# Queries, keys and values of all eight heads in products of 512 columns, with four weight tiles in use at once

## The reference, cut to the part that the change touches

The program is two transformer blocks of 1,024 tokens by 1,024 features in float32. The change touches the projection of the second block to queries, keys and values of eight heads of 64 (three matrices of 1,024 by 512), and the passing on of the Fourier branch's result.

## Time and profile before

| what | value |
|---|---|
| time, median of 3 runs | 2550.42 us (2550.31 to 2551.4) |
| the profiled execution: its own time, its span | 2550.93 us, 2549.1 us |
| granted TensorE clock, mean of the span | 0.999 |
| busy: PE, DVE, ACT | 99%, 71%, 48% |
| first matmul of the queries' first product starts at | 1454.31 us |
| the last tile of values is copied from PSUM by ScalarE (line 2266), start | 1601.73 us |
| idle of PE that the trace shows between these two | none |
| eight transposes of a tile of queries or keys (line 1103) | 0.87 to 0.98 us in the chain |

### The profile page before, as it was taken

The page is one execution under the profiler, slowest core; times in us unless marked ns, Lnnn a source line. Parts: engine busy times, 40 slices in busy tenths (PEclk is TensorE's granted clock), DMA queues, the critical chain, the costliest instruction groups (busy, mean ns, idle before and its releaser), DMA issues.

```text
span 2549.1 us, 41956 instructions
## 1 busy us (share of the span) xinstructions
PE 2526.7 (99%) x16772; PEld 2133.1 (84%) x16772; DVE 1818.3 (71%) x2568; ACT 1218.8 (48%) x1894; POOL 213.7 (8%) x253
## 2 busy tenths in 40 slices
PE   8999999999999999999999999999999999999999
PEld 7888888887888888888988899788887888888887
DVE  7555554559999979797874356788668777778563
ACT  6454444645444444356443223677635555554331
POOL 2232222300000000032000000000000000000000
PEclk9999999999999999999999999999999999999999
DMA  5212111235777799963433323321652444497763
GB/s 161 76 46 75 58 59 35 82 118 177 258 238 251 261 372 336 343 239 110 165 106 104 132 82 125 120 77 40 252 172 94 148 144 166 140 354 258 250 222 134
DMA packets 294769, 419.24 MB, mean 164 GB/s; under 512 B 16432, under 2 KB 163376, under 8 KB 293936
## 3 DMA queue, kind: packets, MB, share of 16 engines
q1 hardware_dynamic: 280320, 364.66, 41.6%
q0 software_dynamic: 14256, 51.91, 5.9%
HBM read 321.08 MB, written 95.42 MB: 163 GB/s over the span
## 4 chain that ended last, share of the span: by engine, by line
PE 78%; DVE 2%; ACT 2%; issue 1%; DVEq 0%; ACTq 0%
PE ps L1066 23%; PE ps L999 7%; PE ps L997 7%; PE ps L1001 7%; PE ps L779 2%; PE ps L781 2%; PE ps L783 2%; PE ps L669 2%; PE ps L653 2%; PE ps L656 2%; PE ps L1198 2%; PE ps L1200 2%; PE ps L1199 2%; PE ps L1239 1%; PE ps L1261 1%; PE ps L1081 1%
## 5 line engine op out<-in xcount | busy, mean ns | idle before, releaser
L997 PE MATMUL ps<-Bh,Ah 128*128 128x512 f32 x896 | 349.6, 390 | 1.4 <-ACT vb L1903 1.4
L999 PE MATMUL ps<-Bh,Al 128*128 128x512 f32 x896 | 348.8, 389 | 1.5 <-DVE Al L2574 1.5
L1001 PE MATMUL ps<-Bl,Ah 128*128 128x512 f32 x640 | 249.0, 389 | 0.0
L1925 ACT ACTIVATE ftr_h<-ftr_r 128x1024 fp32r<-128x1024 f32 x112 | 118.6, 1059 | 239.4 <-DMA ftr_r<-b_scratch 239.0
L779 PE MATMUL ps<-Whi,Hh 128*128 128x256 f32 x736 | 212.0, 288 | 0.0
L1066 PE MATMUL ps<-ftr_h,wgt_h 128*128 128x512 f32 x848 | 210.1, 390 | 0.0
L1066 PE MATMUL ps<-ftr_h,wgt_l 128*128 128x512 f32 x848 | 209.4, 389 | 0.0
L1066 PE MATMUL ps<-ftr_l,wgt_h 128*128 128x512 f32 x848 | 209.4, 389 | 0.0
L781 PE MATMUL ps<-Wlo,Hh 128*128 128x256 f32 x736 | 208.1, 283 | 0.0
L783 PE MATMUL ps<-Whi,Hl 128*128 128x256 f32 x736 | 208.0, 283 | 0.0
L999 PEld LDWEIGHTS ps<-Bh,Al 128*128 128x128 f32 x896 | 168.2, 188 | 37.6 <-DVE Al L2574 2.4
(11 more groups left out here) (418 smaller groups left out, 5648.9 us busy)
## 6 DMA issues: line engine op xcount, KB each, us to landing
b_scratch<-qb SPq DMA_DIRECT2D x224, 256.0 KB, 3.0
wgt_r<-in_m_w SPq DMA_DIRECT2D x112, 512.0 KB, 4.4
ftr_r<-b_scratch SPq DMA_DIRECT2D x112, 512.0 KB, 6.3
pair<-in_m_w SPq DMA_DIRECT2D x128, 256.0 KB, 3.2
Wraw<-in_w_in SPq DMA_DIRECT2D x56, 512.0 KB, 4.2
mraw<-in_w_ada POOLq DMA_DIRECT2D x48, 512.0 KB, 4.2
mraw<-in_m_w1T POOLq DMA_DIRECT2D x32, 512.0 KB, 6.1
other<-in_m_w SPq DMA_DIRECT2D x32, 512.0 KB, 5.6
```

The costliest lines, as they stand in the source:

```text
L997: e.matmul(o, h[:, k, :], Bh[x][:, k, :], start=first and k == 0, stop=False, skip_group_check=not first)
L999: e.matmul(o, l[:, k, :], Bh[x][:, k, :], start=False, stop=False, skip_group_check=not first)
L1001: i = e.matmul(o, h[:, k, :], Bl[x][:, k, :], start=False, stop=k == 3, skip_group_check=not first)
L1925: e.activation(ftr_h[p][:], ftr_r[p][:], ACT.Copy).then_inc(*S("a_hi").tick(2 * G))
```

```diff
@@ -108,8 +108,9 @@
         Hl = at("Hl", [P, 8, T], R, HA + 32768)
         HT = at("HT", [P, 8, T], F, HA + 32768)
         Wraw = [at(f"Wraw{i}", [P, 1024], F, WRA + 4096 * i) for i in range(2)]
-        Whi = [at(f"Whi{i}", [P, 1024], R, WSA + 8192 * i) for i in range(4)]
-        Wlo = [at(f"Wlo{i}", [P, 1024], R, WSA + 8192 * i + 4096) for i in range(4)]
+        slot_at = [*(WSA + 8192 * i for i in range(4)), *(SA + 4096 * i for i in (4, 6, 14))]
+        Whi = [at(f"Whi{i}", [P, 1024], R, o) for i, o in enumerate(slot_at)]
+        Wlo = [at(f"Wlo{i}", [P, 1024], R, o + 4096) for i, o in enumerate(slot_at)]
 
         def sa(name, i, dt=F, shape=(P, 1024)):
             return at(name, list(shape), dt, SA + 4096 * i)
...
@@ -280,9 +281,8 @@
             WT += [cols256(w_in2, c0, 0), cols256(w_in2, c0, 512)]
         WT += [dft_d[par, cs].rearrange("(k p) c -> p k c", p=P) for par in range(2) for cs in range(2)]
         G0 = len(WT)
-        for half in range(2):
-            for c0 in (512, 1024, 1536):
-                WT += [cols256(w_in2, c0 + 256 * half, 0), cols256(w_in2, c0 + 256 * half, 512)]
+        for c0 in (512, 1024, 1536):
+            WT += [w_in2[256 * j:256 * j + 256, c0:c0 + 512].rearrange("(k p) c -> p k c", p=P) for j in range(4)]
         WT += [cols256(w_fo, 128 * m, 0) for m in range(0, 8, 2)]
         WT += [cols256(w_ao, 128 * m, 0) for m in range(0, 8, 2)]
         WT += [cols128(w_o2, 128 * m) for m in range(8)]
...
@@ -414,6 +414,7 @@
         GOUT = {2: (0, 0, 0), 7: (1, 1, 1), 4: (2, 1, 0), 3: (3, 0, 1)}
 
         FO = 3
+        FEED_AT = {("Q", 1): 7, ("K", 0): 8, ("K", 1): 11, ("V", 0): 12}
 
         def gring(s):
             return (s + 4) % 5
...
@@ -503,6 +504,17 @@
 
         def tile(name):
             return psum[PS[name][0]]
+
+        def slot(n):
+            return {4: 4, 5: 5, 6: 6, 7: 0, 8: 1, 9: 2, 10: 3, 11: 0}.get(n - G0, n % 4)
+
+        def slot_free(n):
+
+            if n < 4:
+                return []
+            if 4 <= n - G0 < 7:
+                return [gproduct_full(NG - 1), *gates_out()]
+            return [weight_full(n - {7: 7, 8: 7, 9: 7, 10: 7, 12: 1, 13: 5, 14: 5, 15: 5}.get(n - G0, 4))]
 
         def weight_full(n):
 
...
@@ -1293,21 +1305,51 @@
                     x.then_inc(*S("fo_full").tick(i))
                     GL[n] = i
 
-            for half in range(2):
-                nm = lambda x: (half, x)
-                late = None
-                for which in ("q", "k", "v"):
-                    g = tm(nm(which), H2)
-                    for s in range(2):
-                        if (half, which) == (0, "q"):
-                            pe.wait_ge(S("gate_copy").at(GSTEP[4, 6 + s]), S("gc_sum").at(4 * (6 + s) + 3))
-                        for n in range(16):
-                            next(g)
-                            if (half, which, s, n) == (1, "v", 1, 3):
-                                qk(0)
-                        if late:
-                            turn(nm(late), a2, 4, S("heads").at((half + 1, "qk".index(late[0]), late[1])))
-                        late = (which, s) if which != "v" else None
+            def both_halves(which, s, ws):
+
+                b, occ = take((which, s))
+                for n, _, _ in ws:
+                    WL[n] = b, (occ, 0)
+                empty(b, occ)
+                for t in range(2):
+                    o = psum[b][:, 512 * t:512 * t + 512]
+                    c = slice(128 * (2 * s + t), 128 * (2 * s + t) + 128)
+                    for k in range(8):
+                        n, wh, wl = ws[k // 2]
+                        pe.wait_ge(S("w_hi").at(n), H2.hi_at(k, s // 2))
+                        e.matmul(o, H2.hi[:, k, c], wh[:, k % 2, :], start=k == 0, stop=False)
+                        pe.wait_ge(lo_of(n))
+                        e.matmul(o, H2.hi[:, k, c], wl[:, k % 2, :], start=False, stop=False)
+                        pe.wait_ge(H2.lo_at(k))
+                        i = e.matmul(o, H2.lo[:, k, c], wh[:, k % 2, :], start=False, stop=k == 7)
+                        if k == 7 and t == 1:
+                            full(i, b, occ)
+                        if k % 2:
+                            yield
+
+            def turn_both(which, s):
+
+                b, occ = take(((which, s), "T"))
+                empty(b, occ)
+                pe.wait_ge(S("heads").at((1, "QK".index(which), s)))
+                for cb in range(4):
+                    for t in range(2):
+                        i = e.transpose(psum[b][:, 128 * (2 * cb + t):128 * (2 * cb + t) + 128],
+                                        a2[:, 512 * t + 128 * cb:512 * t + 128 * cb + 128], ident[:])
+                full(i, b, occ)
+
+            late = None
+            for which in ("Q", "K", "V"):
+                ws = [weight((which, "w", j), 2) for j in range(4)]
+                for s in range(4):
+                    if which == "Q" and s < 2:
+                        pe.wait_ge(S("gate_copy").at(GSTEP[4, 6 + s]), S("gc_sum").at(4 * (6 + s) + 3))
+                    for n, _ in enumerate(both_halves(which, s, ws)):
+                        if (which, s, n) == ("V", 3, 1):
+                            qk(0)
+                    if late:
+                        turn_both(*late)
+                    late = (which, s) if which != "V" else None
             for i in range(1, NP):
                 qk(i)
                 tr(i - 1, 0)
...
@@ -1636,21 +1678,18 @@
                 e.dma_start(yl_d[:, k, :], ybl[:].bitcast(F)).then_inc(*S("y_out").tick(k + 1, 16))
                 sp.wait_ge(S("y_out").at(k + 1))
 
-            for which in ("q", "k", "v"):
-                feed(upto(((0, which), 1)))
+            feed(G0 + 12)
+            sp.wait_ge(full_at(("K", 3)), S("y_out").at(0), *gates_out())
+            y_load(0)
             load_bias(0, be, "be", biasE)
             load_bias(0, bm, "bm", biasM)
-            sp.wait_ge(S("y_out").at(0), *gates_out())
-            y_load(0)
-            for which in ("q", "k", "v"):
-                if which != "q":
-                    for s in range(2):
-                        k = 2 * "kv".index(which) + s
-                        y_parts_out(k)
-                        if k < 3:
-                            y_load(k + 1)
-                feed(upto(((1, which), 1)))
-            sp.wait_ge(full_at(((1, "v"), 1)))
+            for k in range(4):
+                y_parts_out(k)
+                if k < 3:
+                    y_load(k + 1)
+                if k == 0:
+                    feed(G0 + 14)
+            sp.wait_ge(full_at(("V", 3)))
             for k in (0, 2):
                 e.dma_start(Yh[:, k:k + 2, :].bitcast(F), yh_d[:, k:k + 2, :]).then_inc(*S("y_back", k // 2).tick(0, 16))
                 e.dma_start(Yl[:, k:k + 2, :].bitcast(F), yl_d[:, k:k + 2, :]).then_inc(*S("y_back", k // 2).tick(0, 16))
...
@@ -1664,6 +1703,8 @@
                     load_bias(pair, bm, "bm", biasM)
                 if (i - FO) % 2 and FO < i < NP:
                     fo_out((i - FO) // 2)
+                if i in (3, 7):
+                    feed(G0 + 14 + (i + 1) // 4)
                 if i in (10, 18, 26):
                     feed(upto(("w_fo", (i - 10) // 4)))
             fo_out(14)
...
@@ -1698,11 +1739,8 @@
 
             def feed(to):
                 for n in range(fed[0], to):
-                    act.wait_ge(S("w_raw", n % 2).at(n))
-                    if n >= 4:
-                        act.wait_ge(weight_full(n - 4))
-                    act.wait_ge(*ring_left(n))
-                    e.activation(Whi[n % 4][:], Wraw[n % 2][:], ACT.Copy).then_inc(*S("w_hi").tick(n))
+                    act.wait_ge(S("w_raw", n % 2).at(n), *slot_free(n), *ring_left(n))
+                    e.activation(Whi[slot(n)][:], Wraw[n % 2][:], ACT.Copy).then_inc(*S("w_hi").tick(n))
                 fed[0] = max(fed[0], to)
 
             def square(stat, i, x, x_at, bufs, n=T):
...
@@ -2231,8 +2269,8 @@
                 e.activation(ybh[:], yb[:], ACT.Copy).then_inc(*S("fy_hi").tick(k))
 
             def weights_between(i):
-                if i in (8, 9):
-                    feed(upto(((1, "v"), 1)) - 9 + i)
+                if i in (1, 5, 7, 9):
+                    feed(G0 + {1: 13, 5: 14, 7: 15, 9: 16}[i])
                 elif i in (11, 19, 27):
                     feed(upto(("w_fo", (i - 11) // 4)))
 
...
@@ -2242,39 +2280,40 @@
                     act.wait_ge(S("fo_out", 0).at(14), S("fo_out", 1).at(15))
                 e.activation(yah[:, k, :], ya[:, k, :], ACT.Copy).then_inc(*S("ya_hi").tick(k))
 
-            for half in range(2):
-                late = None
-
-                for which in ("q", "k", "v"):
-                    for s in range(2):
-                        if s and (half, which) != (1, "v"):
-                            feed(upto(((half, which), 1)))
-                        if late:
```

(152 more changed lines are left out.)

## The result

The changed kernel took 2591.8 us (median of 4 runs, 2590.34 to 2593.42), the kernel before 2550.36 us (4 runs): 41.4 us slower, ratio 1.0165, 95% interval 1.0152 to 1.0177. The profiled execution took 2593.42 us, its span is 2591.6 us and its mean granted clock 0.991.

A forecast was written before the change was run, and what follows sets the result against it. TensorE, running without a gap from 1454.3 to 1601.7 us, was taken to set the end through its cost per matmul and its waits. 9 + 15 + 8 + 6 - 7.5 = +30.5 us gave 2581 us; predicted 2580 us, range 2566 to 2594 us.

The forecast's parts named there:

- 512 columns save 7.5 us: In the projection stage, 576 matmuls of 512 columns replace 1,152 of 256: 138.2 us become 130.8 us, 7.5 us less.
- The first product stands 9 us for its third and fourth weights: Queries' first product, begun at 1454.3 us, waits about 9 us until ScalarE and VectorE have split both weights.
- The last weight of keys and of values is split behind the head work, twice 7.4 us: Keys' and values' last weight, ready about 11.5 us after the start but wanted at 4.1 us: twice 7.4 us.
- The rival, that VectorE's work is the limit and the wait would only move: Follow-up's rival: with that split first, last query and key tiles' transposes wait instead; 2585 us or more, no chance given.
- Groups of three weights, split in a row ahead of a tile's head work, cost 8 us through the third load: Ahead of the second query and key tiles, a third load through two raw buffers delays head work: about 4 us each.
- The other tiles, whose chain of 11.3 us was said to just fit 11.8 us: Elsewhere the chain of about 11.3 us just fits the 11.8 us of product and transposes, so no wait was counted.
- Five resumptions, after waits, at a slower clock cost some 6 us: TensorE restarting after idle stretches: clock 0.86 over 10 us loses 1.4 us; five such cost some 6 us.

## Why the prediction was right, and which of its terms were not

The changed kernel is 41.4 us slower (2591.8 against 2550.4 us), because TensorE, which never waited in this stage before, now waits 30.6 us in five places for weights and head work that come too late, and loses 15.6 us more because its matmuls run at half clock behind these waits. That this is the cause is shown: with four orders mended (the last weight of keys and of values split ahead of the head work, no group of three weights, the query weights loaded ahead of three other transfers, the first softmax ahead of the last Fourier split) and nothing else changed the kernel took 2554.0 us. With no wait over 0.2 us left in the stage it took 2549.8 us, or 2546.9 us with the first softmax ahead of the Fourier split as well; both of these kernels multiply the first tile of queries by its first two weights twice, and so show times and not the right numbers.

- **512 columns save 7.5 us.** Predicted from start-to-start times of 0.12 us at 256 columns and 0.227 us at 512, halving the count of matmuls. With the waits in the stage taken away it ran 139.7 us in place of 147.1 us: 7.4 us. Each matmul started 0.120 and 0.2265 us behind the one before it, so it pays about 13 ns beyond its columns at 2.4 GHz (106.7 and 213.3 ns). The Trainium skill, "TensorE: Matmul & The Clock Gate", section "Wait — 56ns, not 53.3ns?", states about 2.5 ns for matmuls back to back at 2.4 GHz; by that figure the saving would be an estimated 1.4 us. The trace does not agree here, and the measurement decides.
- **The first product stands 9 us for its third and fourth weights.** It stood 7.87 + 0.47 us. With these loads put ahead of three others it stood 5.7 us, so about a third of it is the queue's order; the rest was left in both runs with these loads ahead whose first product uses all four weights.
- **The last weight of keys and of values is split behind the head work, twice 7.4 us.** The head work is VectorE's norm, gain and rotation of a tile. The wait was twice 0.83 + 6.26 us, 14.2 us. Splitting it ahead of the head work took the kernel to 2570.2 us, 21.6 us less: these waits and the slow matmuls behind them, and some slow matmuls behind other waits. The rival, that VectorE's work is the limit and the wait would only move, fell: it moved nowhere, since the split fits where VectorE waited for the next tile's square.
- **Groups of three weights, split in a row ahead of a tile's head work, cost 8 us through the third load.** They cost 3.68 + 4.40 us, 8.1 us. With one weight moved to the next tile on top of the change above, these waits were gone (2559.7 us). The other tiles, whose chain of 11.3 us was said to just fit 11.8 us, kept up: TensorE waited for none of them in the changed kernel, and once for 0.2 us in the kernel with no other wait in the stage.
- **Five resumptions, after waits, at a slower clock cost some 6 us.** This is the step that failed in size: they cost 15.6 us, 3.1 us each. That is the stage of the changed kernel (185.9 us) less the stage with no wait over 0.2 us (139.7 us) and less the 30.6 us of waits. Some 14 us of it are matmuls of the products that start 0.43 us apart in place of 0.227 us, for about 6 us behind each wait; the rest is eight transposes behind each of two waits, 1.59 us in place of 0.79 us. The prediction took 1.4 us for each from 10 us of the kernel before (1600 to 1610 us, clock 0.86), which makes 7 us for five and not 6, and the half clock there lasted only from about 1607.4 to 1610.7 us. In windows of that trace (stretch, length, busy us of PE, PEld, DVE, ACT and POOL, granted clock, DMA share, GB/s):

```profile
1607.00:1611.00 4.00, 3.88 (x18) 2.81 (x18) 3.16 (x11) 0.52 (x3) 0.00 (x0) 0.57 1.01 426
1611.00:1612.00 1.00, 0.22 (x2) 0.23 (x3) 0.94 (x3) 1.00 (x3) 0.00 (x0) 1.00 1.05 442
```

- **Not foreseen: the Fourier result.** Its splits moved from the tiles of queries and keys of the second half to those of values, where the fourth one ends as late as the last product and holds the first softmax. TensorE waited 3.69 us for it after the last product, and the third `qk` started 9.3 us behind that product in place of 5.5 us. Putting the softmax first won 2.9 us. The prediction counted no such term.

The sum said +30.5 us and the result is +41.4 us, 2.2 us under the upper end of the range (2594 us). The waits of the stage were right to 1.4 us (32 said, 30.6 measured); the clock was short by 9.6 us, and the softmax's 3.9 us were missing. Both misses lie on the same side, so it is the width of the range that held the result. 30.6 + 15.6 + 3.9 - 7.4 is 42.7 us, and the two profiled spans are 42.5 us apart.

What is not settled: how much of the 4.4 us that the kernel with all four orders mended is still slower would go if the first product's weights were loaded before the gates' stores, or the last Fourier part stored earlier; neither was tried. In the profiled executions 3.2 us of it lie between the last product and the third `qk`, and 0.4 us in the stage.

## What to carry to other kernels

A product that uses more weights at once wants the last of them early, in its first tile; before costing it by its matmuls, write down for each weight when its slot comes free, when its load lands, and behind which other work each engine splits it. A helper call that waits for a load or a slot belongs where its engine would wait anyway: here the same split cost some 10 us behind a tile's head work and nothing ahead of it. Where TensorE was never idle, cost a wait at its length and at half of the slow stretch that a trace shows behind a like wait: here five waits of 3.7 to 7.9 us cost 3.1 us each beyond their length.

## What the runs showed of the hardware

- After TensorE stood 3.68, 4.40, 6.26 or 7.87 us, 512-column matmuls started 0.43 us apart, which is 512 columns at 1.2 GHz (0.427 us), and later 0.227 us. The Trainium skill, "TensorE: Matmul & The Clock Gate", section "Wait — 56ns, not 53.3ns?", gives N ÷ 1.2 GHz, 426.7 ns at 512 columns, for the cold state; this trace agrees.
- In one run a wait of 3.27 us in the same place was followed by matmuls 0.23 us apart at once, while 4.59 us later in that run was followed by a slow stretch. In the kernel before, waits of 0.90 and 1.10 us, 2 us apart, were followed by a slow stretch of 3.3 us. What decides is not shown by these runs.
- Behind three other loads of 512 KB a weight was used 6.8 us after its issue (1456.97 to 1463.75 us), ahead of them 5.2 us (1455.47 to 1460.66 us): three loads less in front saved 1.6 us of the transfer itself.
